# A routing stage on one core: one operation for the scaled router weights, squares added in pairs, and the tokens moved by VectorE

**Profile.** One profiled execution on the slowest core, in us unless ns is written; L12 is line 12 of the kernel. 1 busy time (PEld: TensorE's weight loads), 2 busy tenths in 40 slices (PEclk: granted clock), 3 DMA queues, 4 the chain that ended last, 5 costly groups with the idle time before them and its releaser, 6 DMA issues. The chain is left out here.

```text
span 2502.1 us, 26791 instructions
## 1 busy us (share of the span) xinstructions
PE 2273.0 (91%) x11316; PEld 1501.5 (60%) x11316; DVE 632.2 (25%) x1464; ACT 477.8 (19%) x891; POOL 188.1 (8%) x246
## 2 busy tenths in 40 slices
PE   6989699978999799889988999999987889999996
PEld 5755378667878666567766544445466744444543
DVE  3556122013220223753222211111111121111112
ACT  1222411111211225443322000000010210000000
POOL 2024000001110114200001000000001000000000
PEclk8999799998999799989988999999989799999998
DMA  6469553422541120100025999999933469999993
GB/s 198 154 229 354 202 205 111 158 68 90 163 142 51 68 101 34 68 34 1 1 107 220 427 428 427 427 427 427 421 141 144 202 271 428 427 426 428 426 427 139
DMA packets 120019, 575.55 MB, mean 230 GB/s; under 512 B 5152, under 2 KB 28281, under 8 KB 95321
## 3 DMA queue, kind: packets, MB, share of 16 engines
q1 hardware_dynamic: 118431, 570.59, 57.3%
q10 hardware_dynamic: 970, 2.23, 0.3%
q0 software_dynamic: 496, 0.97, 0.3%
HBM read 572.72 MB, written 1.05 MB: 229 GB/s over the span
## 5 line engine op out<-in xcount | busy, mean ns | idle before, releaser
L566 PE MATMUL linear_ps<-hT,ring 128*128 128x256 f32 x1344 | 298.7, 385 | 32.5 <-PEq L2286 18.2
L566 PEld LDWEIGHTS linear_ps<-hT,ring 128*128 128x128 f32 x1344 | 259.4, 194 | 71.7 <-issue 35.6
L2650 PE MATMUL ex_u<-ring_extra,ex_xt 128*64 128x512 f32 x1024 | 224.3, 592 | 2.8 <-DMA ring_extra<-in_w 2.8
L2650 PE MATMUL ex_u<-ring,ex_xt 128*64 128x512 f32 x1024 | 223.9, 592 | 1.5 <-issue 1.5
L1816 PE MATMUL dl_front<-dn_src,ring 128*128 128x256 f32 (+1 forms) x512 | 177.5, 503 | 2.4 <-DVE dp_cv L1983 2.4
L2650 PEld LDWEIGHTS ex_u<-ring_extra,ex_xt 128*64 128x64 f32 x1024 | 74.9, 137 | 148.4 <-issue 148.4
L2650 PEld LDWEIGHTS ex_u<-ring,ex_xt 128*64 128x64 f32 x1024 | 75.2, 137 | 145.0 <-issue 145.0
L1259 PE MATMUL ffn_ps<-hT,ring 128*128 128x256 f32 x704 | 153.9, 382 | 5.9 <-PEq L441 5.9
L1259 PEld LDWEIGHTS ffn_ps<-hT,ring 128*128 128x128 f32 x704 | 134.9, 192 | 24.9 <-issue 6.3
L2739 DVE TENSOR_TENSOR ex_hid<-ex_sil,ex_u 128x512 f32<-128x512 f32 x32 | 34.8, 1088 | 425.1 <-PE ex_u L2650 425.1
L1816 PEld LDWEIGHTS dl_front<-dn_src,ring 128*128 128x128 f32 x512 | 100.0, 200 | 65.6 <-issue 57.9
(11 more groups left out here) (516 smaller groups left out, 2670.0 us busy)
## 6 DMA issues: line engine op xcount, KB each, us to landing
ring<-in_w SPq DMA_DIRECT2D x96, 2048.0 KB, 18.8
ring_extra<-in_w SPq DMA_DIRECT2D x96, 2048.0 KB, 20.6
ring<-in_ada_w SPq DMA_DIRECT2D x24, 2048.0 KB, 8.4
ring<-in_ffn_w_up SPq DMA_DIRECT2D x22, 1024.0 KB, 6.6
ring<-in_w_in SPq DMA_DIRECT2D x8, 2048.0 KB, 8.9
ring<-in_w_in_a SPq DMA_DIRECT2D x8, 2048.0 KB, 8.2
ring<-in_w_in_b SPq DMA_DIRECT2D x6, 2048.0 KB, 20.7
ring<-in_ffn_w_down SPq DMA_DIRECT2D x5, 2048.0 KB, 7.8
```

The costliest lines, as they stand in the source:

```text
L566: mm = pe.matmul(ps[:, q % banks, 0:n], w[:, k, j * P:(j + 1) * P], src[:, k, 0:n], start=k == 0, stop=k == kc - 1)
L2650: mm = pe.matmul(u[H * a:H * a + H, i, :], xt[:, b, k, H * a:H * a + H], w[a][:, 512 * k:512 * k + 512], start=k == 0, stop=k == KC - 1, s ...
```

**Timings so far.**

| what | value |
| --- | --- |
| time, median of 3 | 2503.82 us (2498.84 to 2504.2) |
| the profiled execution: time, span | 2503.9 us, 2502.1 us |
| TensorE (PE) busy, share of the span | 2273.0 us, 91% |
| VectorE (DVE), ScalarE (ACT), GpSimd (POOL) busy | 632.2, 477.8, 188.1 us |
| first routing stage: first instruction | 1325.80 us |
| its square root (ACT, L2429) | starts at 1341.11 us |
| its last matmul ends (PE, L2417) | 1350.02 us |
| its addition of the shift to the tokens (POOL, L2377, two of 128x1024) | 4.64 us from 1348.90 us |
| its last operation (DVE, L2528) | starts at 1355.91 us, 0.23 us |
| first matmul of the experts' stage (L2616) | starts at 1357.66 us |
| second routing stage: first instruction, square root, first matmul of the experts | 1977.17, 1992.89, 2009.53 us |
| 2030 to 2450 us, the second layer's experts | PE busy 418.57 of 420 us, DMA share 1.01, 427 GB/s |

**Reference program.**

```
x = x + gt_m * y
hf = rmsnorm(x, norm_ffn[i]) * (1 + sc_f) + sh_f            # 256 x 1024
pg = softmax(hf @ router_g); gi = argmax(pg)                # 4 groups
le = (hf @ router_e).reshape(t, 4, 8); le_sel = le[gi]      # 8 experts of the group
pk, ik = top_k(softmax(le_sel), 2)
wts = pg_sel * pk / sum(pk)
out = sum over the two experts of wts * ((silu(h @ w1[e]) * (h @ w3[e])) @ w2[e])
x = x + gt_f * out
```

**Change tried.** It acts on the routing stage alone, and so twice in a run. The router weights are scaled by GpSimd in one operation where there were eight. The matmuls that spread the shift come ahead of the logits, and no longer between the transposes. GpSimd adds the squares of two pairs of column blocks each, so that TensorE sums 4 blocks for each half of the tokens and not 8. VectorE moves the turned tokens out of PSUM, scales them and adds the shift in one operation each (four of 128x512); ScalarE did the moving and GpSimd the adding. The counting matmuls stand ahead of the fourth group of transposes.

```diff
@@ -2327,6 +2327,7 @@
     NG = N_GRP + N_EXP
     with K.stage() as st:
         rw = K.routers[:, l]
+        gain = lambda k: gains[:, k:k + 1]
         rg = K.sb("rt_rg", [P, KC, NG], ctx=st)
         gx = K.hT
         sq = K.sb("rt_sq", [P, KC, T], ctx=st)
@@ -2362,40 +2363,55 @@
         def _(sp):
             K.issue(sp, K.used)
 
+        wide = lambda q: sq[:, 2 * q:2 * q + 2, :]
+
         @block.gpsimd
         def _(pool):
-            for k in range(KC):
-                pool.tensor_scalar(rg[:, k, :], rw[:, k, :], gain(k), None, ALU.mult).then_inc(weighed.sem, weighed.tick())
+            pool.tensor_tensor(rg[:, :, :], rw, gains.unsqueeze(2).broadcast_to([P, KC, NG]), ALU.mult).then_inc(weighed.sem, weighed.tick())
             pool.memset(lg[:, :, :], -BIG).then_inc(made.sem, made.tick())
             pool.memset(R["place"][:, :, N_EXP:], -1.0).then_inc(made.sem, made.tick())
             pool.memset(R["weight"][:, :, N_EXP:], 0.0).then_inc(made.sem, made.tick())
             pool.iota(iota[:, :], pattern=[[1, N_EXP]], base=0, channel_multiplier=0,
                               allow_small_or_imprecise_dtypes=True).then_inc(made.sem, made.tick())
-            for t in range(TT):
-                pool.wait_ge(moved.sem, moved.at(2 * (t + 1)))
-                pool.wait_ge(rowed.sem, rowed.at(3))
-                pool.tensor_tensor(R["tokens"][:, t, :], R["tokens"][:, t, :], srow[:, :], ALU.add).then_inc(shifted.sem, shifted.tick())
+            for q in (0, 1):
+                pool.wait_ge(squared.sem, squared.at(2 * q + 2))
+                pool.tensor_tensor(wide(2 * q), wide(2 * q), wide(2 * q + 1), ALU.add).then_inc(shifted.sem, shifted.tick())
 
         @block.tensor
         def _(pe):
             for k in range(KC):
                 mm = pe.matmul(b_ps[:, 0:NG], shift(k).broadcast_to([P, P]), rw[:, k, :], start=k == 0, stop=k == KC - 1)
             mm.then_inc(biased.sem, biased.tick())
+            for q in range(2):
+                for j in range(4):
+                    mm = pe.matmul(s_ps[:, q, j * P:(j + 1) * P], shift(4 * q + j).broadcast_to([P, P]), K.ident[:, :],
+                                   start=True, stop=True)
+                mm.then_inc(moved_bias.sem, moved_bias.tick())
             for t in range(TT):
                 for k in range(KC):
                     if t == 0:
-                        pe.wait_ge(weighed.sem, weighed.at(k + 1))
+                        if k == 0:
+                            pe.wait_ge(weighed.sem, weighed.at(1))
                         pe.wait_ge(added.sem, added.at(k + 1))
                     mm = pe.matmul(l_ps[:, t * NG:(t + 1) * NG], K.xT[:, k, t * P:(t + 1) * P], rg[:, k, :],
                                    start=k == 0, stop=k == KC - 1)
             mm.then_inc(full.sem, full.tick())
+            sums = (0, 1, 4, 5)
             for t in range(TT):
-                for k in range(KC):
-                    if t == 0 and k % 2 == 0:
-                        pe.wait_ge(squared.sem, squared.at(k // 2 + 1))
-                    mm = pe.matmul(n_ps[:, t:t + 1], sq[:, k, t * P:(t + 1) * P], K.ones[:, 0:1], start=k == 0, stop=k == KC - 1)
+                for k in sums:
+                    if t == 0 and k % 4 == 0:
+                        pe.wait_ge(shifted.sem, shifted.at(k // 4 + 1))
+                    mm = pe.matmul(n_ps[:, t:t + 1], sq[:, k, t * P:(t + 1) * P], K.ones[:, 0:1], start=k == 0, stop=k == sums[-1])
             mm.then_inc(sized.sem, sized.tick())
             for q, (a, c) in enumerate(quads):
+                if q == 3:
+                    pe.wait_ge(chosen.sem, chosen.at(1))
+                    pe.matmul(c_ps[:, 0:N_EXP], K.incl[:, 0, :], hot[:, 0, 2, :], start=True, stop=True)
+                    pe.matmul(c_ps[:, N_EXP:2 * N_EXP], K.incl[:, 0, :], hot[:, 1, 2, :], start=True, stop=False)
+                    pe.matmul(c_ps[:, N_EXP:2 * N_EXP], K.ones[:, :], hot[:, 0, 2, :], start=False, stop=True)
+                    pe.matmul(c_ps[:, 2 * N_EXP:3 * N_EXP], K.ones[:, :], hot[:, 0, 2, :], start=True, stop=False)
+                    pe.matmul(c_ps[:, 2 * N_EXP:3 * N_EXP], K.ones[:, :], hot[:, 1, 2, :], start=False,
+                              stop=True).then_inc(counted.sem, counted.tick())
                 if q >= 2:
                     pe.wait_ge(moved.sem, moved.at(q - 1))
                 if a == 0:
@@ -2403,25 +2419,12 @@
                 for j in range(4):
                     mm = pe.transpose(t_ps[:, q % 2, j * P:(j + 1) * P], gx[:, c + j, a * P:(a + 1) * P], K.ident[:, :])
                 mm.then_inc(turned.sem, turned.tick())
-                if q < 2:
-                    for j in range(4):
-                        mm = pe.matmul(s_ps[:, q, j * P:(j + 1) * P], shift(4 * q + j).broadcast_to([P, P]), K.ident[:, :],
-                                       start=True, stop=True)
-                    mm.then_inc(moved_bias.sem, moved_bias.tick())
-            pe.wait_ge(chosen.sem, chosen.at(1))
-
-            pe.matmul(c_ps[:, 0:N_EXP], K.incl[:, 0, :], hot[:, 0, 2, :], start=True, stop=True)
-            pe.matmul(c_ps[:, N_EXP:2 * N_EXP], K.incl[:, 0, :], hot[:, 1, 2, :], start=True, stop=False)
-            pe.matmul(c_ps[:, N_EXP:2 * N_EXP], K.ones[:, :], hot[:, 0, 2, :], start=False, stop=True)
-            pe.matmul(c_ps[:, 2 * N_EXP:3 * N_EXP], K.ones[:, :], hot[:, 0, 2, :], start=True, stop=False)
-            pe.matmul(c_ps[:, 2 * N_EXP:3 * N_EXP], K.ones[:, :], hot[:, 1, 2, :], start=False,
-                      stop=True).then_inc(counted.sem, counted.tick())
 
         @block.scalar
         def _(act):
             for i in range(KC // 2):
                 act.wait_ge(added.sem, added.at(2 * i + 2))
-                act.activation(sq[:, 2 * i:2 * i + 2, :], K.xT[:, 2 * i:2 * i + 2, :], ACT.Square,
+                act.activation(wide(i), K.xT[:, 2 * i:2 * i + 2, :], ACT.Square,
                                scale=D ** -0.5).then_inc(squared.sem, squared.tick())
             act.wait_ge(biased.sem, biased.at(1))
             act.activation(bias[:, :], b_ps[:, 0:NG], ACT.Copy).then_inc(rowed.sem, rowed.tick())
@@ -2429,16 +2432,10 @@
             act.activation(root[:, :], n_ps[:, 0:TT], ACT.Sqrt, bias=K.epsb[:, :]).then_inc(rooted.sem, rooted.tick())
             for k in range(KC):
                 act.activation(gx[:, k, :], K.xT[:, k, :], ACT.Copy, scale=gain(k)).then_inc(scaled.sem, scaled.tick())
-            for q, (a, c) in enumerate(quads):
-                act.wait_ge(turned.sem, turned.at(q + 1))
-                if q == 0:
-                    act.wait_ge(inverted.sem, inverted.at(1))
-                act.activation(by_row(R["tokens"][:, a, :], c), t_ps[:, q % 2, :].rearrange("t (q k) -> t k q", k=KC), ACT.Copy,
-                               scale=root[:, a:a + 1]).then_inc(moved.sem, moved.tick())
-                if q < 2:
-                    act.wait_ge(moved_bias.sem, moved_bias.at(q + 1))
-                    act.activation(by_row(srow[:, :], c), s_ps[:, q, :].rearrange("t (q k) -> t k q", k=KC),
-                                   ACT.Copy).then_inc(rowed.sem, rowed.tick())
+            for q in range(2):
+                act.wait_ge(moved_bias.sem, moved_bias.at(q + 1))
+                act.activation(by_row(srow[:, :], 4 * q), s_ps[:, q, :].rearrange("t (q k) -> t k q", k=KC),
+                               ACT.Copy).then_inc(rowed.sem, rowed.tick())
             act.wait_ge(tops.sem, tops.at(1))
             for t in range(TT):
                 act.activation(ex[:, t, 0:N_GRP], lg[:, t, 0:N_GRP], ACT.Exp, bias=sel[:, t, 4:5], accum_out=ex[:, t, 4:5]).then_inc(size.sem, size.tick())
@@ -2498,6 +2495,12 @@
                                       ALU.is_equal).then_inc(own.sem, own.tick())
             dve.wait_ge(own.sem, own.count)
             dve.tensor_tensor(hot[:, :, 2, :], hot[:, :, 0, :], hot[:, :, 1, :], ALU.add).then_inc(chosen.sem, chosen.tick())
+            dve.wait_ge(rowed.sem, rowed.at(3))
+            for q, (a, c) in enumerate(quads):
+                dve.wait_ge(turned.sem, turned.at(q + 1))
+                dve.scalar_tensor_tensor(out=by_row(R["tokens"][:, a, :], c), in0=t_ps[:, q % 2, :].rearrange("t (q k) -> t k q", k=KC),
+                                         scalar=root[:, a:a + 1], in1=by_row(srow[:, :], c), op0=ALU.mult,
+                                         op1=ALU.add).then_inc(moved.sem, moved.tick())
             dve.wait_ge(exps.sem, exps.at(2))
             dve.wait_ge(size.sem, size.at(2))
             dve.tensor_scalar(ex[:, :, 6:7], ex[:, :, 5:6], 1.0, None, ALU.add).then_inc(own.sem, own.tick())
```

More of the change, by code:

```diff
@@ L2312, in _, with stage_moe_head @@
                 dve.tensor_tensor(dst[:, c, :], cv[:, c, :], proj[:, c, :], ALU.mult)
-def stage_moe_head(K, l, y, gate, gain, shift, R):
+def stage_moe_head(K, l, y, gate, gains, shift, R):
     nc = K.nc
@@ L2951, in second_block @@
             K.extra_slots(slots)
```

(4 more changed lines are left out.)

**Predicted.** The routing stage was taken as bound by TensorE up to the root, then by VectorE's small operations. Savings of 3.5, 0.5 and 2 x 1 us made 6 of 2503.8 us: 2498 us predicted, between 2492 and 2504.

**After the run.** The edit hardly moved the run time (-0.45%).

The changed kernel took 2485.09 us, median of 8 executions (2482.03 to 2497.46); the kernel before, beside it, took 2499.95 us (8 executions, 2491.78 to 2504.2). The ratio is 0.9955 with a 95% interval of 0.9935 to 0.9974: faster by 0.26% to 0.65%. A second set gave 0.995 (0.9926 to 0.9973).

The account below looks back on a forecast made before the run.

Parts of the forecast that it names:

- half the sums: TensorE ahead of the root: 32 matmul records in 6.97 us become 16, which saves 3.5 us.
- the spreading at half clock: TensorE ahead of the root: gains 16 records that spread the shift, 3.7 us there, about 1.8 at full clock.
- GpSimd's waits: Ahead of the root: GpSimd's single scaling ends TensorE's waits for it, some tenths of a us.
- the 2.5 stated: First layer, ahead of the root: 2.5 us saved with the spreading early, at full clock.
- the 3.5 in the sum: First layer's entry in the forecast sum: 3.5 us, with a share for a clock that holds.
- a share for a clock that holds: First layer: more than 2.5 us saved if its dense matmuls hold the clock up; 3.5 in the sum.
- The second layer, ahead of the root: Clock down nearly from 2 us into the stage, so little saved; 0.5 us in the sum.
- Behind the root: After the square root, VectorE's and ScalarE's changes together save about 1 us a layer.
- the tokens' move to VectorE: After the root: VectorE gets four moves of 128x512, about 0.75 us each, perhaps 1 us with the strided read.
- ScalarE's earlier exponentials: After the root: ScalarE reaches the exponentials about 3 us earlier, in return for VectorE's four moves.
- What it saves should reach the end nearly whole: Routing stage's saving: next stage starts when it ends; experts are then paced by their own matmuls and transfers.
- the way to a slower kernel: After the root: clock stays at half, moves exceed 1 us, layers end 1.5 us later: 2507 us; slower 0.07.

**Why the prediction was right or wrong.**

It was wrong: 2498 us was forecast, with a range from 2492 to 2504, and 2485.09 was measured. The forecast was a gain of 6 us; the ratio of 0.9955 is 11 us. The direction, and TensorE's work ahead of the routing stage's square root (the root) as the main source, were right. What the two routing stages save was put at half its size, a loss of 4.5 us behind the first layer's experts was put at nothing, and the forecast was counted down from one of two groups of executions. Two traces of the same group give a net gain of 7.1 us. That this is close to 6 is luck: the stages saved 12.5 us, and 5.4 us were lost elsewhere.

- **The main cause.** The kernel is faster because TensorE reaches the root sooner in both routing stages, 9.8 us into the first and not 15.3, and 12.6 us into the second and not 15.7. That is 8.6 of the 12.5 us; the other 3.9 lie behind the root. Two parts of the change do most of it. With the squares summed unpaired again the roots came 3.4 and 3.1 us later, and the stages were longer by as much. With the shift's spreading put back between the transposes the root came 2.4 us later in the first layer and 0.2 us earlier in the second, and the part behind it was 1.4 us longer in each. Together that is 11.6 of the 12.5 us.
- **The clock decides what the spreading costs.** The forecast set 3.5 us saved by half the sums against 3.7 us paid for the spreading at half clock, or 1.8 at full clock. This mechanism was right: the spreading's 16 records took 2.03 us at full clock in the first layer and 3.59 at half in the second. But these terms, with some tenths for GpSimd's waits, make about 2 us in the first layer, not the 2.5 stated or the 3.5 in the sum, and about 0.2 in the second, not 0.5.
- **The first layer, ahead of the root:** 3.5 us were forecast and 5.5 measured. The forecast had the clock fall some 5 us into the stage, as before, with a share for a clock that holds. With the spreading's 128-column matmuls ahead of the 36-column logits the granted clock was 1.00 until the logits were done, 7 us into the stage: 32 logit records took 3.66 us. With the spreading put back, 18 of them took 4.05 at 0.51.
- **The second layer, ahead of the root:** 0.5 us was forecast and 3.1 measured, and this is the step that failed by most. The clock did fall 2 us into the stage, as forecast, but I let it stay down. The granted clock was 0.50 while the shift was spread and 0.95 in the window of the logits behind it, which took 3.9 us and not about 7. With the spreading put back behind them, the logits took 7.02 us at 0.50. So here the spreading paid for itself through the logits, and the root's gain is that of half the sums. The Trainium skill, "TensorE: Matmul & The Clock Gate", Part 1, says that throttling is the default and that activity releases it. By that rule, the trace agrees, as far as it goes: the clock rose behind 3.6 us of spreading. It stayed at 0.50 all through the one-column sums of the kernel before.
- **Behind the root** about 1 us a layer was forecast and 1.9 and 2.0 measured, and the reason was wrong. I took it from the tokens' move to VectorE and from ScalarE's earlier exponentials. With the tokens moved by ScalarE and GpSimd again, but the spreading early, the stages were within 0.15 us of the changed kernel's. What shortens this part is mostly that the spreading no longer stands between the transposes: with it there, VectorE waited 2.54 us for the shift's rows and the part behind the root was 1.4 us longer. VectorE's first operation after the exponentials did fall from 1.27 us to 0.16. Of the way to a slower kernel that the forecast named, one piece came true: the clock stayed at 0.50 behind the root, and the last move waited 2.13 us for its transposes. The moves took 0.70 to 0.75 us and not over 1.
- **"What it saves should reach the end nearly whole"** failed too, the other way. The two stages gave 12.5 us, and from the first one's start to the end 7.1 were left. Of the rest, 4.5 us went in the passage from the first layer's experts to the next norm, 2.3 us before and 6.8 after, where ScalarE, first to go on, waited for TensorE's sequencer. Eight idle matmuls at the end of the routing stage, which restore the number of TensorE's matmuls, brought it to 2.1 us, and what runs from the first routing stage's start to the end then took 1163.8 us, 12.5 less than before: the gain whole. That trace is of the lower group; in the upper group the median with the idle matmuls was 12.0 us below the kernel before. The idle matmuls change nothing that the passage computes, and they stand some 470 us ahead of it. In each of the four traces with the long passage a block of 16 KB landed in the code-loading queue inside the waiting, and in each of the four with the short one it had landed some 9 us ahead. So the wait depends on where code falls in the blocks in which it is loaded. The Trainium skill, "Runtime: NRT & Kernel Launch", Instruction fetch mechanics, says that code comes in blocks of 16 KiB while earlier code runs, and that a taken branch whose target isn't there yet makes the engine wait for the transfer. The trace agrees: in the kernel's code the passage is a branch over the experts' leftover part, no operation of which ran, and the blocks landed as told.
- **The base.** The forecast was counted down from 2503.8 us, which belongs to the upper of two groups of executions, some 12 us apart, that differ ahead of the first routing stage; 14 of 31 executions of the kernel before took about 2492. The changed kernel fell in the lower group 12 times of 18, and 5 times of the 8 that gave 2485.09. In the upper group alone its median is 2495.9 us, inside the forecast's range, and 7.6 us below the kernel before, as the traces say (7.1). That the measured ratio is larger is in part this mixture.

What stays open: why the executions fall in two groups, and whether the change alters their shares. No trace of the changed kernel in its lower group was taken, so the 9.9 us there, and that the idle matmuls gained hardly anything there (medians of 2480.8 and 2482.0 us), are not explained. The single operation that scales the router weights was not tried alone; 0.8 us of the stages are left for it and for how the parts combine.

**What to carry to other kernels.**

Look for dense matmuls of TensorE's that can stand ahead of narrow ones. Here 16 records of spreading, moved from behind the sums to ahead of the logits, shortened the two stages by 5.2 us: 2.3 ahead of the roots, where the logits then ran at full clock, and 2.9 behind them, where VectorE no longer waited for the rows. An operation moved to an idle engine is worth what it unblocks, here 0.1 us. When instructions are removed, look at what happens at branches far behind them before taking the measured gain for the whole: 4.5 of 12.5 us went there, and eight idle matmuls brought them back in the trace.

**What the runs showed of the hardware that was not expected.**

VectorE and GpSimd slowed each other. The eight residual sums took 3.25 us beside GpSimd's eight small scalings, 3.70 beside the single large one, and 4.72 with GpSimd's first addition of squares beside them as well. That addition took 1.57 us, and the second, with VectorE idle, 1.27. An operation on two elements took 1.27 us while GpSimd added 128x1024, and 0.16 without. The changed kernel:

```profile
1326.17 4.72 DVE L2450 SCALAR_TENSOR_TENSOR xT<-hT,mods,xT 128x256 f32<-128x256 f32 x8 [32.48 <-PEq L543]
...
1329.04 1.57 POOL L2378 TENSOR_TENSOR rt_sq<-rt_sq 128x512 f32<-128x512 f32 x1 [1.99 <-ACT rt_sq L2427]
...
1331.63 1.27 POOL L2378 TENSOR_TENSOR rt_sq<-rt_sq 128x512 f32<-128x512 f32 x1 [1.02 <-ACT rt_sq L2427]
```

It cost nothing here, as TensorE was spreading the shift in that time; with the spreading put back, TensorE waited 0.99 us for these sums.

GpSimd's price for the scaling went with the number of operations and not with their size: eight of 128x36 took 4.50 us, one of 128x288 took 0.67. The two are also different operations, TENSOR_SCALAR and TENSOR_TENSOR, and their shares in this were not parted.

The two groups of executions also show in the granted clock. Its mean over an execution was 0.947 to 0.950 in the lower group and 0.939 to 0.944 in the upper, with one exception, the changed kernel's execution of 2487.35 us at 0.942. Between 400 and 600 us, ahead of all that was changed, it was 0.94 or 0.95 in the six traces of the upper group and 0.97 in the two of the lower; the rows are of the changed kernel, whose first routing stage began at 1326.2 us, and of the one with idle matmuls, where it began at 1313.2:

```profile
400.00:600.00 200.00, 170.59 (x673) 130.49 (x672) 41.50 (x86) 34.12 (x75) 10.19 (x12) 0.94 0.30 102
```

```profile
400.00:600.00 200.00, 170.34 (x687) 131.31 (x686) 39.17 (x86) 35.77 (x79) 9.06 (x11) 0.97 0.30 100
```

The first 62 us don't tell the groups apart. There the clock was 0.94 in both traces of the lower group and 0.83 in five of the upper, but 0.97 in the sixth, with all squares summed by TensorE, whose first routing stage began at 1324.7 us all the same.
